# Moving branch blocks between head stages, one gate block to other banks, and one ScalarE copy ahead of a sigmoid

## The chip, the cores and the metric

One Trainium2 chip, eight cores, one launch. Every core computes 64 of the 512 tokens of the output; there is no traffic between cores, and each reads its own weights from HBM. The time is device microseconds of the slowest core. PE is the matrix engine, DVE the vector engine, ACT the scalar engine, POOL GpSimd, SP the engine that issues nearly all loads.

## The reference

```python
x = x + 0.5 * swiglu(rmsnorm(x, ffn1_norm), ffn1_w_gu, ffn1_w_down)
h = rmsnorm(x, mix_norm)
(xm, o_pre, i_pre, f_pre, qa, ka, va, qx, g_pre) = split(h @ w_in)
xc = silu(causal_conv(xm, m_conv_w, m_conv_b))
h_m = mlstm_chunkwise(headwise(xc, m_wq), headwise(xc, m_wk) * M_HD ** -0.5, headwise(xm, m_wv), ig, lf)
y_m = sigmoid(o_pre) * head_rmsnorm(h_m, m_head_norm)
y_a = head_rmsnorm(diff_attention(qa, ka, va, positions, rel_bias, lam), a_head_norm) * (1 - lam_init)
y_x = cross_attention(qx, rmsnorm(mem, mem_norm), w_mem_kv)
g = sigmoid(g_pre + b_gate)
merged = g[0] * (y_m @ w_branch_m) + g[1] * (y_a @ w_branch_a) + g[2] * (y_x @ w_branch_x)
x = x + merged @ w_out
x = x + 0.5 * swiglu(rmsnorm(x, ffn2_norm), ffn2_w_gu, ffn2_w_down)
return rmsnorm(x, final_norm)
```

The sizes: 512 tokens, width 1024, four mLSTM heads of 512, eight attention heads, four cross-attention heads over 256 memory rows, feed-forward width 2816, all in float32.

## The kernel before, in words

The work runs in one order that is written out by hand for each engine; the engines keep step by semaphores. The stages on PE are: the first feed-forward half for all 512 tokens (gate, up and down blocks); then the queries and keys of the cross-attention; then four head stages h = 0 to 3 of the mLSTM; then the differential attention; then the merge, `w_out`, and the second feed-forward half for the core's 64 tokens.

Weights come as blocks of 1 MiB, in the order of the list `BLOCKS`. SP issues their loads in that order, each into a slot of a ring (`SLOTS`, `ring()`); a load waits until the block that held the slot last is done on PE (`block_done`). A slot may also have a gate, a block after which its memory is free for the ring. In the head stages eight slots are open, so a load waits, as a rule, for the block eight loads ahead of it. The four slots at 16 to 40 KB hold `h_hl`, which the attention reads in `turn_x`; their gate is block `("bm", 5)`.

There are two kinds of block. A fill block (`xm` for the next head, `ka` in the last head stages; two a head stage, `fill_blocks`) is applied to all tokens in two tiles of 24 matmuls; before PE can use it ACT splits it (`hi`, L546) and DVE makes the remainder (`lo`, L880). An own block (all others here) is applied to the core's 64 tokens in 8 or 16 matmuls straight from the ring (`own`, L1343). Head stage h runs, on PE: first fill block; `wq`; two `o` blocks; place 0 of the branch; `wk`; place 1; four gate blocks `g` (`qa` in stage 2); place 2; second fill block, between its tiles the scores; place 3; the sum over values. The value block `wv` of a head stands in the next stage.

The dictionary `BRANCH` says which branch block stands at which place of which stage: `bx` are the four blocks of `y_x @ w_branch_x`, `bm` the eight of `y_m @ w_branch_m`. Both add up in bank 3, `bx` first; after the last `bx` DVE multiplies the bank by its gate into `merged` (`bx_used`), and `bm_block(0)` waits for that. `bm_block(2m)` waits for the rows of head m.

Two other places. In the first feed-forward half, `gate_block(i)` on PE writes banks 0 and 1 (`pair[0]`) and waits until DVE has scaled block i - 1 out of them (`gate_scaled`, L948); that scale of block 0 waits for the root of the mean square, which PE sums into bank 4 and ACT turns into `rinv`. In head stage 0, ACT copies the transposed weights of the cross-attention (`x_turns`, L698) after the sigmoid of the output gate (L745), which waits for block `("o", 0, 1)`; PE mixes the memory with the copy (`pm_sum`, L1589).

Of the kernel before, what the change touches and what calls it, by code (L numbers as in the profile page):

```python
# [20 lines left out]
D = 1024  # L21
# [41 lines left out]
GATE = {0: 2, 1: 0, 3: 1}  # L63


BRANCH = {1: [("bx", c) for c in range(4)], 2: [("bm", 0), None, ("bm", 1)], 3: [("bm", m) for m in range(2, 5)]}


def branch_at(h, place):
# [34 lines left out]
def weight_blocks():  # L104
    order = []

    def split(name, tensor, index, kts=KD, cols=COLS):
        order.append((name, tensor, index, kts, cols, True))

    def plain(name, tensor, index, kts, cols):  # L110
        order.append((name, tensor, index, kts, cols, False))

    def branch(h, place):
        name = branch_at(h, place)
        if name:
            plain(name, f"w_{name[0]}", name[1], 2, D)

    split(("gate1", 0), "gu1", 0)
    for p, (lo, hi) in enumerate(PARTS):
        for i in range(lo, hi):  # L120
            split(("up1", i), "gu1", GU + i)
            if i + 1 < GU:
                split(("gate1", i + 1), "gu1", i + 1)
        for c in range(4):
            split(("down1", p, c), f"down1_{p}", c, 2 * (hi - lo))
    split(("if", 0), "w_if", 0, KD, P)
    order.append(fill_shape(("xm", 0)))
    for c in range(4):
        plain(("qx", c), "w_qx", c, 2, D)
    order.append(fill_shape(("xm", 1)))  # L130
    for h in range(X_HEADS):
        plain(("xk", h), "w_xk", h, 2, D)
    for h in range(M_HEADS):
        if h:
            plain(("wv", h - 1), "wv", h - 1, MK, M_HD)
        f0, f1 = fill_blocks(h)
        order.append(fill_shape(f0))
        plain(("wq", h), "wq", h, MK, M_HD)
        for c in range(2):
            plain(("o", h, c), "w_o", 2 * h + c, 4, M_HD)  # L140
        branch(h, 0)
        plain(("wk", h), "wk", h, MK, M_HD)
        branch(h, 1)
        if h == 0:
            for c in range(4):
                plain(("xv", c), "w_xv", c, 4, 2 * X_HD)
        order.extend(side_blocks(h))
        branch(h, 2)
        order.append(fill_shape(f1))
        branch(h, 3)  # L150
    plain(("wv", M_HEADS - 1), "wv", M_HEADS - 1, MK, M_HD)
    for name in fill_blocks(M_HEADS):
        order.append(fill_shape(name))
    plain(("bm", 5), "w_bm", 5, 2, D)
    for half in range(2):
        plain(("va", 2 * half), "w_va", 2 * half, KD, COLS)
        plain(("va", 2 * half + 1), "w_va", 2 * half + 1, KD, COLS)
        plain(("bm", 6 + half), "w_bm", 6 + half, 2, D)
    for name in ("ba", "out"):
        for c in range(4):  # L160
            plain((name, c), f"w_{name}", c, 2, D)
    for i in range(GU + 2):
        if i < GU:
            for kh in range(2):
                plain(("gu2", i, kh), "gu2", 2 * i + kh, 4, 2 * COLS)
        if i >= 2:
            plain(("down2", i - 2), "down2", i - 2, 2, D)
    return order
# [11 lines left out]
def hi_slots():  # L180
# [4 lines left out]
    for i, n in enumerate(SPLIT):  # L185
# [9 lines left out]

SLOTS = ([(144 + 8 * i, None) for i in range(4)] + [(136, ("up1", 3)), (192, ("if", 0))]
         + [(128, ("wq", 0)), (120, ("wk", 0))] + [(176 + 8 * i, ("ka", 3)) for i in range(2)]
         + [(16 + 8 * i, ("bm", 5)) for i in range(4)]
         + [(80, ("va", 0)), (88, ("va", 0)), (48, ("va", 1)), (64, ("va", 2)), (72, ("va", 2)), (96, ("va", 2)),
            (56, ("va", 3))])  # L200

# [40 lines left out]
def build_in(nc, t, ctx):  # L242
# [137 lines left out]
    def bank(b):  # L380
        return pair[b // 2][:, b % 2, :]
# [65 lines left out]
    def done(engine, name):  # L447
        engine.wait_ge(block_done, NUMBER[name] + 1)
# [80 lines left out]
    def _(act):  # L529
# [28 lines left out]
        def rsqrt_mean(count, out, ln, src, n):  # L558
            ln_table()
            act.wait_ge(norm_summed, count)  # L560
            link(a.activation(ln, src, ACT.Ln, bias=eps_c[:, 0:1], scale=1.0 / n))
            a.activation(out, ln, ACT.Exp, scale=-0.5).then_inc(root_made, 1)
# [15 lines left out]
            x_hi(2 * g + 1)  # L578
            a.activation(sq[:, 2 * g:2 * g + 2, :], xT[:, 2 * g:2 * g + 2, :], ACT.Square).then_inc(sq_made, 1)
        ahead(("gate1", 0))  # L580
        rsqrt_mean(ROOT["ffn1"], rinv[:, :], lnv[:, :], bank(4), D)

        def bias_step(i):
            act.wait_ge(bias_summed, i + 1)
# [63 lines left out]
        def silu(x):  # L648
            h, e = divmod(x, MK)
            act.wait_ge(conv_made, x + 1)  # L650
            a.activation(xc[h % 2][:, e, :], xc[h % 2][:, e, :], ACT.Silu).then_inc(silu_made, 1)
# [64 lines left out]
        for h in range(M_HEADS):  # L716
            f0, f1 = fill_blocks(h)
            more = h + 1 < M_HEADS
            x0 = MK * (h + 1)

            def after_tile(f, j):
                if more:
                    tap3(x0 + 2 * f + j)

            if h:
                act.wait_ge(pv_ready, h)
                rows(f"p{h - 1}", bank(6)[:, COLS:])
            after_tile(0, 0)
            if h:
                head_sq(h - 1)  # L730
            if more:
                silu(x0)
            after_tile(0, 1)
            if h == 0:
                x_exps()
            done(act, ("wq", h))
            rows(f"q{h}", bank(5)[:, 0:COLS])
            if h:
                head_rms(h - 1)
            if more:  # L740
                silu(x0 + 1)
            done(act, ("o", h, 1))
            if h:
                act.wait_ge(y_tok_made, h)
            a.activation(o_f[:, :], bank(4)[:, 0:COLS], ACT.Sigmoid).then_inc(o_made, 1)  # L745
            if h == 0:
                x_turns()
                for n in range(4):
                    pm_copy(n)
            token_major(h, 0)  # L750
            done(act, ("wk", h))
            rows(f"k{h}", bank(5)[:, 0:COLS])
            token_major(h, 1)
            if h == 0:
                done(act, ("xv", 3))
                rows("yx", bank(3))
            hi_of(f1)
            token_major(h, 2)
            if h == QA_HEAD:
                done(act, ("qa", 3))  # L760
                rows("qa", bank(4))
            else:
                act.wait_ge(g_added, list(GATE).index(h) + 1)
                a.activation(g_sig[:, GATE[h], :], g_sig[:, GATE[h], :], ACT.Sigmoid).then_inc(g_sig_made, 1)
            hi_of(next_fill(h))
            after_tile(1, 0)
            token_major(h, 3)
            act.wait_ge(scored, h + 1)
            a.activation(s_row[:, :], bank(6)[:, 0:COLS], ACT.Copy).then_inc(s_row_made, 1)
            if more:  # L770
                silu(x0 + 2)
            after_tile(1, 1)
            if more:
                silu(x0 + 3)
# [91 lines left out]
    def _(dve):  # L866
# [77 lines left out]
        def scale_gate(i):  # L944
            done(dve, ("gate1", i))
            if i:
                dve.wait_ge(act_made, i)
            v.tensor_tensor(gate_s[:, :, :], pair[0][:, :, :], r_both, ALU.mult).then_inc(gate_scaled, 1)  # L948

        r_both = rinv[:, :].unsqueeze(1).to_broadcast([P, 2, S])  # L950
        dve.wait_ge(gains_loaded, 16)
# [200 lines left out]
        for h in range(M_HEADS):  # L1152
# [52 lines left out]
                taps(x0 + 3)  # L1205
            else:
                ka_copy(3)
            if h == 1:
                dve.wait_ge(g_sig_made, 1)
                done(dve, ("bx", 3))  # L1210
                v.tensor_tensor(merged[:, :], bank(3), g_sig[:, 2, :], ALU.mult).then_inc(bx_used, 1)
# [104 lines left out]
    def _(pe):  # L1316
# [110 lines left out]
            ins.then_inc(bias_summed, 1)  # L1427

        def gate_block(i):
            if i:  # L1430
                pe.wait_ge(gate_scaled, i)
                all_tokens(("gate1", i), [pair[0][:, j, :] for j in range(2)], h_hl)


        for k in range(KD):
            if k % 2 == 0:
                pe.wait_ge(first_lo_made, k // 2 + 1)
            pe.wait_ge(x_ready, k + 1)
            if k + 1 == KD:
                pe.wait_ge(sq_added, 1)  # L1440
                mm(bank(4), ones[:, :], sq[:, 0, :], start=True, stop=True).then_inc(norm_summed, 1)
            for b in range(2):
                for j in range(2):
                    c = slice(j * P, (j + 1) * P)
                    ins = product(pair[b][:, j, :], first_hi[:, k // 2, b, k % 2, c], first_lo[:, k // 2, b, k % 2, c],
                                  h_hl[:, 0, k, :], h_hl[:, 1, k, :], k == 0, k + 1 == KD)
                if k + 1 == KD:
                    ins.then_inc(block_done, 1)
# [350 lines left out]
        turn_probs(1)  # L1799
        scores(2)  # L1800
        scores(3)
        for i in range(1, 8):
            turn_x(i)
        turn_probs(2)
        turn_probs(3)
        scores(4)
        scores(5)
        bm_block(5)
        mix_x(0)
        mix_x(1)  # L1810
        turn_probs(4)
# [4 lines left out]
        mix_x(3)  # L1816
        turn_probs(6)
        turn_probs(7)
        mix_x(4)
        va_block(0, 0)  # L1820
        va_block(0, 1)
# [181 lines left out]
```

## Time and profile before

| what | value |
|---|---|
| time, median of 3 runs | 857.54 us (854.56, 857.54, 877.93) |
| the profiled execution's own time | 851.54 us |
| its span on the slowest core (core 3) | 849.4 us |
| spans of the eight cores | 838.6 to 849.4 us |
| PE busy in the span | 812.3 us (96%) |
| DVE, ACT busy | 330.7 us (39%), 279.2 us (33%) |
| moved by DMA | 166.56 MB, 196 GB/s over the span |

The span runs from the first to the last instruction of a core; the own time of the execution is 2.1 us longer than the longest span.

### The profile page before, as it was taken

What the parts mean: (1) busy time and instruction counts of PE and PEld (TensorE: products, weight loads), DVE (VectorE), ACT (ScalarE), POOL (GpSimd) and SP (SyncE); (2) the same over time, 40 slices, a digit from 0 to 9 for tenths busy, and PEclk for the clock granted to TensorE, in tenths of its full rate; (3) what the DMA queues carried; (4) which work ended last, traced back from release to release, by engine and by line L of the source; (5) the groups of instructions that cost most, each with busy time, mean ns of one, the idle gap of its engine ahead of it and who ended that gap; (6) DMA issues with size and microseconds to landing.
All of it is one profiled execution on the core that took longest, in us unless ns stands there. A gap on an engine that the chain in (4) does not pass through costs nothing.

```text
span 849.4 us, 10044 instructions; the slowest of 8 cores (838.6 to 849.4 us)
## 1 busy us (share of the span) xinstructions
PE 812.3 (96%) x4309; PEld 587.8 (69%) x4309; DVE 330.7 (39%) x457; ACT 279.2 (33%) x355; POOL 25.5 (3%) x52
## 2 busy tenths in 40 slices
PE   4999999999999999999999999899999999999995
PEld 3778878888888888887566476465664777854542
DVE  4596553334443333475661143242522244111000
ACT  5533531122222112245454235234433224323012
POOL 0100010000000000000000000000000210000000
PEclk9999999999999999999999999899999999999998
DMA  8523352222222222145866886958859849499994
GB/s 236 196 88 110 112 174 100 100 99 91 76 88 98 95 87 75 63 147 186 269 226 217 280 296 206 332 205 275 321 193 339 291 152 294 194 330 334 348 343 177
DMA packets 25595, 166.56 MB, mean 196 GB/s; under 512 B 3472, under 2 KB 4000, under 8 KB 6864
## 3 DMA queue, kind: packets, MB, share of 16 engines
q1 hardware_dynamic: 23584, 160.18, 55.0%
q0 software_dynamic: 1968, 5.75, 2.4%
q8 instruction: 34, 0.56, 0.3%
q14 instruction: 9, 0.07, 0.0%
HBM read 164.61 MB, written 1.31 MB: 195 GB/s over the span
## 4 chain that ended last, share of the span: by engine, by line
PE 85%; DMA 9%; ACT 3%; DVE 3%; issue 1%; SPq 0%; ACTq 0%; DVEq 0%
PE pair L1328 20%; PE pair L1330 20%; PE pair L1329 20%; PE pair L1343 12%; DMA w_raw<-in_w_xm 4%; DMA w_raw<-in_down 4%; PE pair L1771 3%; DVE w_lo L880 1%; ACT w_hi L546 1%; PE pair L1699 1%; DMA first_raw<-in_gu_first 1%; PE pair L1719 1%; PE pair L1589 1%; PE pair L1568 1%; PE pair L1735 1%; PE pair L1363 1%
## 5 line engine op out<-in xcount | busy, mean ns | idle before, releaser
L1328 PE MATMUL pair<-h_hl,w_hi 128*128 128x512 f32 x520 | 209.1, 402 | 7.3 <-DVE w_lo L880 6.0
L1330 PE MATMUL pair<-h_hl,w_lo 128*128 128x512 f32 x520 | 204.4, 393 | 0.0
L1329 PE MATMUL pair<-h_hl,w_hi 128*128 128x512 f32 x520 | 204.3, 393 | 0.0
L880 DVE TENSOR_TENSOR w_lo<-w_raw,w_hi 128x2048 fp32r<-128x2048 f32 (+2 forms) x45 | 99.9, 2220 | 117.8 <-ACT w_hi L546 117.6
L546 ACT ACTIVATE w_hi<-w_raw 128x2048 fp32r<-128x2048 f32 (+2 forms) x45 | 83.4, 1853 | 155.5 <-PE pair L1330 113.1
L1328 PEld LDWEIGHTS pair<-h_hl,w_hi 128*128 128x128 f32 x520 | 98.7, 190 | 36.6 <-issue 15.3
L1330 PEld LDWEIGHTS pair<-h_hl,w_lo 128*128 128x128 f32 x520 | 98.6, 190 | 21.3
L1329 PEld LDWEIGHTS pair<-h_hl,w_hi 128*128 128x128 f32 x520 | 98.9, 190 | 19.7 <-issue 0.2
L1328 PE MATMUL pair<-act_hl,w_hi 128*128 128x512 f32 x176 | 68.6, 390 | 0.0
L1329 PE MATMUL pair<-act_hl,w_hi 128*128 128x512 f32 x176 | 68.5, 389 | 0.0
L1330 PE MATMUL pair<-act_hl,w_lo 128*128 128x512 f32 x176 | 68.5, 389 | 0.0
L1343 PE MATMUL pair<-w_raw,h_own 128*64 128x512 f32 (+1 forms) x288 | 51.8, 501 | 0.0
L1343 PE MATMUL pair<-w_raw,n_f 128*64 128x256 f32 x352 | 40.3, 380 | 2.2 <-DMA w_raw<-in_gu 2.0
L1043 DVE SCALAR_TENSOR_TENSOR xc<-xm_f,par,xc 128x512 f32<-128x512 f32 x48 | 36.0, 751 | 10.9 <-ACT xc L645 9.7
L1328 PEld LDWEIGHTS pair<-act_hl,w_hi 128*128 128x128 f32 x176 | 33.0, 188 | 7.2 <-issue 0.4
L1343 PEld LDWEIGHTS pair<-w_raw,n_f 128*64 128x64 f32 x352 | 25.0, 137 | 18.7 <-issue 6.4
L1330 PEld LDWEIGHTS pair<-act_hl,w_lo 128*128 128x128 f32 x176 | 33.0, 188 | 6.9
L1329 PEld LDWEIGHTS pair<-act_hl,w_hi 128*128 128x128 f32 x176 | 33.0, 188 | 6.8
L1343 PEld LDWEIGHTS pair<-w_raw,h_own 128*64 128x64 f32 x288 | 19.7, 137 | 24.5 <-issue 20.3
L1011 DVE SCALAR_TENSOR_TENSOR xT<-pair,xT 128x512 f32<-128x512 f32 x24 | 16.5, 690 | 45.3 <-PE pair L1330 45.2
L645 ACT ACTIVATE xc<-xm_f,par 128x512 f32<-128x512 f32 x16 | 12.9, 814 | 51.8 <-DVE xm_f L1037 51.8
L1771 PE MATMUL pair<-a_T,x_tok 128*128 128x256 f32 x128 | 28.6, 381 | 0.9 <-DVE a_T L1234 0.9
(283 smaller groups left out, 802.7 us busy)
## 6 DMA issues: line engine op xcount, KB each, us to landing
w_raw<-in_gu SPq DMA_DIRECT2D x42, 1024.0 KB, 9.3
w_raw<-in_down SPq DMA_DIRECT2D x19, 1024.0 KB, 16.8
w_raw<-in_w_g SPq DMA_DIRECT2D x12, 1024.0 KB, 7.8
w_raw<-in_w_xm SPq DMA_DIRECT2D x8, 1024.0 KB, 11.6
w_raw<-in_w_o SPq DMA_DIRECT2D x8, 1024.0 KB, 15.2
w_raw<-in_w_bm SPq DMA_DIRECT2D x8, 1024.0 KB, 12.3
w_raw<-in_w_qx SPq DMA_DIRECT2D x4, 1024.0 KB, 5.7
w_raw<-in_w_xk SPq DMA_DIRECT2D x4, 1024.0 KB, 8.6
```

Of the source, the lines that this page charges most:

```text
L546: a.activation(w_hi[hi_slot][:, 0:kts * cols], w_raw[slot][:, 0:kts * cols], ACT.Copy)\
L645: a.activation(xc[h % 2][:, e, :], xm_f[h % 2][:, e, 3:3 + S], ACT.Identity, bias=pcol("m_conv_b", x), scale=pcol("m_conv_w", 16 * 3 + x)) ...
L880: v.tensor_tensor(w_lo[slot][:, w], w_raw[slot][:, w], w_hi[HI[i][0]][:, w].bitcast(F32), ALU.subtract)\
L1011: v.scalar_tensor_tensor(out=xT[:, m, :], in0=bank(4 + m % 4), scalar=0.5, in1=xT[:, m, :], op0=ALU.mult, op1=ALU.add).then_inc(x_added, 1)
L1043: ins = v.scalar_tensor_tensor(out=xc[h % 2][:, e, :], in0=xm_f[h % 2][:, e, tap:tap + S], scalar=pcol("m_conv_w", 16 * tap + x), in1=xc[h ...
L1328: mm(out, wh, xh, start=first, stop=False)
L1329: mm(out, wh, xl, start=False, stop=False)
L1330: return mm(out, wl, xh, start=False, stop=last)
L1343: ins = mm(out[half_rows(half), :], tile, w[:, k, half, :], start=first and k == 0, stop=last and k == kts - 1, tile_position=(0, half * Q))
L1363: ins = nc.tensor.transpose(bank(7)[:, j * P:(j + 1) * P], src[:, j * P:(j + 1) * P], ident)
L1568: ins = mm(bank(3)[half_rows(half), p * MEM:(p + 1) * MEM], qk_x[:, 2 * p + half, k, :], mem_f[:, k, :], start=k == 0, stop=k == KD - 1, t ...
L1771: ins = mm(bank(1 - n % 2)[:, j * COLS:(j + 1) * COLS], x_tok[:, st, k * P:(k + 1) * P], a_T[half][:, st, :, :].rearrange("p h q -> p (h q ...
```

## The change

Three edits. The `bx` and `bm` blocks move to other places: `bx` from stage 1 alone to stages 1 and 2, `bm` 0 to 2 from stages 2 and 3 to stage 3, `bm` 3 and 4 from stage 3 into the attention, and `bm` 5 further back in it; the order of the loads and the gate of four slots follow, and so does the place of `merged` on DVE. Gate block 1 of the first feed-forward half goes to banks 4 and 5, without its wait, and the sum of squares goes from bank 4 to bank 6. On ACT `x_turns` goes ahead of the wait and the sigmoid.

```diff
-BRANCH = {1: [("bx", c) for c in range(4)], 2: [("bm", 0), None, ("bm", 1)], 3: [("bm", m) for m in range(2, 5)]}
+BRANCH = {1: [None, None, ("bx", 0), ("bx", 1)], 2: [None, ("bx", 2), None, ("bx", 3)],
+          3: [None, ("bm", 0), ("bm", 1), ("bm", 2)]}
...
-    plain(("bm", 5), "w_bm", 5, 2, D)
+    for m in range(3, 6):
+        plain(("bm", m), "w_bm", m, 2, D)
...
-         + [(16 + 8 * i, ("bm", 5)) for i in range(4)]
+         + [(16 + 8 * i, ("bm", 4)) for i in range(4)]
...
-        rsqrt_mean(ROOT["ffn1"], rinv[:, :], lnv[:, :], bank(4), D)
+        rsqrt_mean(ROOT["ffn1"], rinv[:, :], lnv[:, :], bank(6), D)
...
+            if h == 0:
+                x_turns()
             done(act, ("o", h, 1))
             if h:
                 act.wait_ge(y_tok_made, h)
             a.activation(o_f[:, :], bank(4)[:, 0:COLS], ACT.Sigmoid).then_inc(o_made, 1)
             if h == 0:
-                x_turns()
                 for n in range(4):
                     pm_copy(n)
...
-            v.tensor_tensor(gate_s[:, :, :], pair[0][:, :, :], r_both, ALU.mult).then_inc(gate_scaled, 1)
+            v.tensor_tensor(gate_s[:, :, :], pair[2 if i == 1 else 0][:, :, :], r_both, ALU.mult).then_inc(gate_scaled, 1)
...
-            if h == 1:
+            if h == 2:
                 dve.wait_ge(g_sig_made, 1)
                 done(dve, ("bx", 3))
                 v.tensor_tensor(merged[:, :], bank(3), g_sig[:, 2, :], ALU.mult).then_inc(bx_used, 1)
...
         def gate_block(i):
-            if i:
+            if i > 1:
                 pe.wait_ge(gate_scaled, i)
-                all_tokens(("gate1", i), [pair[0][:, j, :] for j in range(2)], h_hl)
+            all_tokens(("gate1", i), [pair[2 if i == 1 else 0][:, j, :] for j in range(2)], h_hl)
...
-                mm(bank(4), ones[:, :], sq[:, 0, :], start=True, stop=True).then_inc(norm_summed, 1)
+                mm(bank(6), ones[:, :], sq[:, 0, :], start=True, stop=True).then_inc(norm_summed, 1)
...
-        for i in range(1, 8):
+        for i in range(1, 4):
             turn_x(i)
+        bm_block(3)
+        for i in range(4, 8):
+            turn_x(i)
+        bm_block(4)
         turn_probs(2)
         turn_probs(3)
         scores(4)
         scores(5)
-        bm_block(5)
         mix_x(0)
         mix_x(1)
...
         turn_probs(6)
         turn_probs(7)
+        bm_block(5)
         mix_x(4)
```

## Rows read from the trace of the kernel before

**Rows 1.** The page's list of busy time, share of the span, instructions.

```profile
PE 812.3 (96%) x4309; PEld 587.8 (69%) x4309; DVE 330.7 (39%) x457; ACT 279.2 (33%) x355; POOL 25.5 (3%) x52
```

**Rows 2.** Spans of two cores and their granted clock.

```profile
core 0: 838.6 us, clock 0.998
...
core 3: 849.4 us, clock 0.990
```

**Rows 3.** Waits of PE on core 3: us in total, times, longest.

```profile
PE pair L1328 <- DVE w_lo L880: 6.0, 4, 3.0
PE pair L1343 <- DMA w_raw<-in_gu: 2.0, 2, 1.6
...
PE pair L1771 <- DVE a_T L1234: 0.9, 1, 0.9
PE pair L1756 <- ACT x_tok L785: 0.9, 1, 0.9
```

**Rows 4.** Timeline of PE, core 3: start, us, operation, idle before it.

```profile
38.50 0.50 PE L1328 MATMUL pair<-h_hl,w_hi 128*128 128x512 f32 x1 [1.28 <-DVE gate_s L948]
...
49.62 1.12 PE L1466 MATMUL pair<-pos_r,sign_row 1*128 1x512 f32 x2
...
459.58 7.17 PE L1589 MATMUL pair<-x_T,mem_tok 128*128 128x256 f32 x32 [1.22 <-ACT x_T L698]
...
487.17 0.47 PE L1328 MATMUL pair<-h_hl,w_hi 128*128 128x512 f32 x1 [1.89 <-DVE w_lo L880]
...
538.98 1.89 PE L1343 MATMUL pair<-w_raw,yx 128*64 128x512 f32 x8
543.84 0.76 PE L1328 MATMUL pair<-h_hl,w_hi 128*128 128x512 f32 x1 [2.97 <-DVE w_lo L880]
...
652.33 0.47 PE L1328 MATMUL pair<-h_hl,w_hi 128*128 128x512 f32 x1 [0.95 <-DVE w_lo L880]
```

**Rows 5.** Chain that ended last, core 3, head stage 1: start, us, what.

```profile
526.23 13.21 DMA w_raw<-in_w_xm
539.46 1.92 ACT w_hi L546
541.40 2.30 DVE w_lo L880
```

**Rows 6.** Stretches of core 3: busy times, granted clock, DMA share, GB/s.

```profile
474.00:478.00 4.00, 4.00 (x34) 2.25 (x32) 0.00 (x0) 0.60 (x1) 0.95 (x1) 1.00 1.02 283
526.00:530.00 4.00, 4.00 (x32) 2.45 (x32) 0.42 (x1) 3.02 (x5) 0.00 (x0) 1.00 1.02 322
542.00:546.00 4.00, 2.16 (x5) 1.81 (x6) 2.29 (x2) 0.63 (x1) 0.00 (x0) 0.62 1.02 340
546.00:552.00 6.00, 6.00 (x20) 4.71 (x20) 1.59 (x1) 1.91 (x1) 0.00 (x0) 0.69 1.00 333
750.00:770.00 20.00, 18.14 (x121) 7.54 (x118) 3.72 (x8) 4.47 (x10) 0.00 (x0) 1.00 1.00 321
790.00:810.00 20.00, 20.00 (x146) 10.16 (x144) 1.40 (x4) 2.14 (x8) 0.00 (x0) 1.00 0.99 345
```

**Rows 7.** Timeline of ACT, core 3, end of the first o blocks.

```profile
457.36 1.28 ACT L745 ACT_TABLE_LOAD   x1
...
458.93 0.59 ACT L698 ACTIVATE x_T<-pair 128x512 f32<-128x512 f32 x1
```

**Rows 8.** Timeline of DVE, core 3, product of the first gate and up blocks.

```profile
47.57 1.22 DVE L985 TENSOR_TENSOR act_f<-gate_s,pair 128x1024 f32<-128x1024 f32 x1
```

**Rows 9.** Timeline of SP's queue, core 3: first load of the last stage, store.

```profile
734.67 14.72 SPq L471 DMA_DIRECT2D w_raw<-in_gu  x6
...
845.88 1.26 SPq L476 DMA_DIRECT2D out<-y_out  x2
```

**Rows 10.** The same of core 0.

```profile
722.19 14.72 SPq L471 DMA_DIRECT2D w_raw<-in_gu  x6
...
835.17 1.28 SPq L476 DMA_DIRECT2D out<-y_out  x2
```

## The prediction

> **What bounds the kernel now.** First the page's list of busy time: PE is busy 812.3 us, 96% of the span [rows 1], so the most that any reordering can give on this core is the 37 us in which PE is idle, plus what a lower clock costs. Second the spans by core: core 0 ends at 838.6, core 3 at 849.4 [rows 2]. All eight cores run the same instructions, so those 10.8 us are something that the slow cores meet and the fast ones don't. Third the waits of PE on core 3: 6.0 us of it is for `w_lo`, the split of a fill block, and 0.9 and 0.9 are in the attention [rows 3]; gate block 1 waits 1.28 for DVE's scale and the memory mix 1.22 for ACT's copy [rows 4]. These five lines are the ground on which the change can earn anything.
>
> The `w_lo` wait, place by place [rows 4]: 1.89 us in head stage 0, 2.97 in stage 1, 0.95 in stage 3 (the rest of the 6.0, some 0.2, in stage 2). The chain says what stands behind it in stage 1 [rows 5]: the load of the fill block is issued at 526.23 and takes 13.21 us to land, then ACT's copy 1.92, then DVE's 2.30, then PE. In those microseconds the DMA engines are full: share 1.02, 322 GB/s [rows 6], so one block of 1 MiB takes 1.049 MB / 322 GB/s = 3.26 us, while PE uses up an own block in 1.89 [rows 4]. A long run of own blocks therefore puts the loads behind, by 1.4 us each, and the fill block at the end of the run waits. After the wait of 2.97 the granted clock is 0.62 over 542 to 546 and 0.69 over 546 to 552 [rows 6], that is part of the time at 1.2 GHz in place of 2.4: 4 x 0.38 + 6 x 0.31 = 3.4 us.
>
> The last stage matters for whether a gain arrives. Its 33 loads (22 of `gu2`, 11 of `down2`) are 34.6 MB; at 345 GB/s with the DMA engines full [rows 6] they take 100.3 us, and from the first of these loads to the store there are 845.88 - 734.67 = 111.2 us on core 3 [rows 9] and 835.17 - 722.19 = 113.0 on core 0 [rows 10]. PE waits there only 2.0 us for the `gu` loads [rows 3]. So DMA and PE are nearly level at the end: a gain ahead of it counts only if the first `gu` load is issued earlier too.
>
> **The change, part by part.** *Gate block 1 on its own banks.* PE loses the wait of 1.28, and the block begins at 38.50 - 1.28 = 37.2. DVE's scale of block 0 stays where it is, since it needs `rinv`. What is late next: the block's 48 matmuls and the spread of the positions behind them end at 49.62 + 1.12 = 50.7 [rows 4], then at 49.4; up block 1 follows and waits for `act_f`, which is made at 47.57 + 1.22 = 48.8 [rows 8]. Covered by 0.6 us; if the cover is gone, at most the 1.3 is lost. The sum in bank 6 costs nothing: its matmul and its reader are the same. Gain 1.3.
>
> *The ACT copy ahead of the sigmoid.* Now the table load (1.28) at 457.36 and the sigmoid come first and the copy starts at 458.93 [rows 7]. Ahead of them it starts near 457.4 and ends 0.59 later, at 458.0; PE is in the second `o` block until 459.58 - 1.22 = 458.4 [rows 4], so it finds the copy made. What is delayed is the table load and the sigmoid, by 0.6, to about 459.5; queued behind them is the first copy of the mixed memory, and PE delivers that only after a quarter of its 7.17 us, at 458.4 + 1.8 = 460.2. Gain 1.2.
>
> *Branch blocks, the mLSTM stages.* No matmul is added or lost, only places and loads move. Between the two fill blocks stage 1 now runs 11 own blocks and will run 9 (`bx` 0 and 1 behind, 2 and 3 gone to stage 2); stage 2 goes from 10 to 9, stage 3 from 11 to 10. The second fill block's load is still eight loads behind the one whose end releases it (the first `o` block in place of `bx` 0), and between that release and PE's need lie seven own blocks, as before. What differs is the queue: from the end of the first fill block on, five loads were issued up to and including the fill's, and will be three. Two loads fewer bring the landing 2 x 3.26 = 6.5 us forward, and PE comes 2 x 1.89 = 3.8 earlier: net 2.7 of the 2.97, so about 0.3 stays. One block fewer in stages 2 and 3 is worth 1.4 each, more than the 0.2 and 0.95 there. The 1.89 of stage 0 lies ahead of every moved block and stays. Together 6.0 falls to some 2.2: gain 3.8 (bounds: 2.5 if the landing is no better than 2 us, 4.1 if nothing stays). With the wait goes the low clock behind it, 3.4 (bounds 0 and 3.4; I take 3.4, since on core 0, with no such wait, the mean clock is 0.998 against 0.990 [rows 2]).
> Who else is moved: DVE's `merged` (one 128x512 product) goes to the end of stage 2, where PE still has the sum over values to do; `bm` 0, which waits for it, comes half a stage later. The loads of `bx` 2, 3 and `bm` 0 to 2 are issued at least seven own blocks or a fill block ahead of use. SP issues in order, so a late one would hold all behind it; none is.
>
> *Branch blocks, the attention.* It takes in `bm` 3 and 4, 3.8 us that stage 3 gives up: no net time. But `bm` 3 among the `turn_x` steps gives ACT 1.9 us where PE waited 0.9 for `x_tok`, and `bm` 5 ahead of `mix_x(4)` does so for the 0.9 on `a_T` [rows 3]. Where `bm` 5 stood it covered DVE's two sums behind `turn_probs(3)`; the two score matmuls, 1.7 us, are still there for it. Gain 1.8 (bounds 0.9 and 1.8).
>
> *The last stage.* Its first loads wait for `va` block 0, ahead of which all of `bm` 3 to 5 stand before and after, and the slots of the later loads are released by the same blocks as before. So it moves as a whole, and its length is that of core 3, 111.2, up to that of core 0, 113.0: 0 to 1.8 us longer, I take 0.9.
>
> Sum on core 3: 1.3 + 1.2 + 3.8 + 3.4 + 1.8 - 0.9 = 10.6, so the span goes from 849.4 to 838.8; core 0 gains 1.3 + 1.2 + 1.8 = 4.3 and ends near 834, no longer far from it. The execution's own time goes from 851.5 to 840.9, a ratio of 0.9875. The median of the runs shown is 857.54, 6 us over that execution; times 0.9875 it is 846.8, and the lowest run, 854.56, gives 843.9. I say **846**.
>
> **The rivals.** *The waits for fill blocks stay* (the landing is set by something other than the own blocks ahead). For it: the wait of stage 0 is there with no branch block near it. Against: the same loads on core 0 make no wait. Then only 4.3 is gained: 847.2 for this execution, some 853 in the median.
> *The last stage takes the gain back.* Core 0 runs 12.5 us ahead of core 3 into it [rows 9, 10]; if the cores come into step, all demand full rate at once. At 321 GB/s, as over 750 to 770, in place of 345 [rows 6], its loads take 107.8 us, 7.5 more: 848.4 here, 854 in the median. Against: at 345 over 790 to 810 the DMA share is 0.99, with the other cores loading too.
> *Slower.* The same mechanism at the rate of 474 to 478, 283 GB/s at full share, where the cores are nearly in step [rows 6]: 122.2 us for the last loads, 22 more, some 863 here and 869 in the median. It decides from 34.6 MB / (100.3 + 11.5) us = 310 GB/s: below that the whole gain is gone.
> The Trainium skill, page HBM Reference, section Specifications, says that two cores of a pair share a domain's bandwidth, some 358 GB/s each when both stream. The 345 of both cores shown agrees, and by that rule cores in step would keep it; an estimate by its figure is 97 us for the last loads, so it speaks against the slower case.
> *More than forecast*: the stage 0 wait and its low clock go as well, some 3.5 more, 843.
>
> **How the numbers follow.** The forecast has 0.67, the waits that stay 0.13, the last stage 0.09, slower 0.03, more 0.08. The forecast's own range is 842 to 850 by its bounds and by which run the ratio is laid on. The range of 838 to 857 takes in the smaller-gain rivals and the gain on top of the profiled execution, and leaves out the slower case. Within 2% of 857.54 (about what a measurement of this kernel can tell from no change) is 840.4 to 874.7: faster 0.10, same 0.87, slower 0.03.
>
> **What would show it.** In the profile after: no wait of PE on `gate_s` L948 nor on `x_T` L698; one `w_lo` wait near 1.9 on core 3 and little else; no waits on `x_tok` and `a_T`; the first `gu` load near 723, with 111 to 113 us from it to the store; a spread of the cores of 5 us or less. Wrong would be: a `w_lo` wait over 1 us in stages 1 to 3, a wait in front of `bm` 0 or `bm` 3, or more than 115 us behind the first `gu` load.

## The result, and the profile after

The changed kernel takes 846.6 us in the median (844.39 to 847.85), against 854.56 and 857.54 of the kernel before; ratio 0.9861, interval 0.9811 to 0.991. (Executions in which one die granted a clearly lower clock than the other are left out of all ratios, and before's two others, 877.93 and 882.09, were of that kind.) The forecast was 846, from a ratio of 0.9875. So the time came out as forecast, and it is within the 2% that count as no change here. The profile says that it did so partly for another reason. In the two profiled executions the span falls by 3.7 us only, from 849.4 [rows 2] to 845.7, where the sum promised 10.6.

First the page of the slowest core after (core 4): PE's busy time, and the GB/s of the 40 slices, the last stage in the last five.

```profile
span 845.7 us, 10043 instructions; the slowest of 8 cores (836.5 to 845.7 us)
...
PE 811.1 (96%) x4309; PEld 586.8 (69%) x4309; DVE 330.6 (39%) x457; ACT 278.4 (33%) x355; POOL 25.5 (3%) x52
...
GB/s 250 172 101 111 113 174 100 99 93 77 86 94 100 100 88 75 63 150 187 248 249 182 305 310 165 337 195 285 312 197 331 272 163 342 227 332 342 342 341 172
```

PE's work is as before [rows 1]; the last stage draws 332 to 342 GB/s until its loads are done, never the 283 of the rival "slower". Then the spans of all cores:

```profile
core 0: 838.2 us, clock 0.997
core 1: 844.1 us, clock 0.996
core 2: 843.0 us, clock 0.997
core 3: 838.1 us, clock 0.996
core 4: 845.7 us, clock 0.993
core 5: 838.9 us, clock 0.997
core 6: 842.3 us, clock 0.997
core 7: 836.5 us, clock 0.996
```

One core of each pair (0 and 1, 2 and 3, ...) still ends 5 to 7 us behind the other; before it was 8 to 10, and other cores were behind (1, 3, 5, 7 before; 1, 2, 4, 6 now). So core 4 is what answers to core 3 of before. Its waits of PE (us in total, times, longest):

```profile
PE pair L1331 <- DVE w_lo L883: 4.3, 2, 3.2
...
PE pair L1616 <- ACT xm_tok L657: 1.8, 2, 0.9
```

Against [rows 3]: `a_T` and `x_tok` are gone, as are `gate_s` and `x_T` of [rows 4], on every core. `w_lo` has two waits left of four. And there is a line that before did not have: 1.8 us for `xm_tok`, in two waits of 0.9, the same on all eight cores. PE's timeline of core 4 gives the places (idle before an operation in brackets):

```profile
486.45 0.77 PE L1331 MATMUL pair<-h_hl,w_hi 128*128 128x512 f32 x1 [3.20 <-DVE w_lo L883]
...
528.64 0.66 PE L1616 MATMUL pair<-cst,xm_f 128*128 128x128 f32 x4 [0.89 <-ACT xm_tok L657]
...
580.08 0.66 PE L1616 MATMUL pair<-cst,xm_f 128*128 128x128 f32 x4 [0.89 <-ACT xm_tok L657]
...
644.01 0.47 PE L1331 MATMUL pair<-h_hl,w_hi 128*128 128x512 f32 x1 [1.07 <-DVE w_lo L883]
```

The waits of stages 1 and 2 for the fill block are gone. Stage 0's has grown from 1.89 [rows 4] to 3.20, and stage 3 keeps 1.07 (0.8 to 1.5 on the slower cores). What ACT does ahead of the new wait stands in its own timeline, core 4, head stage 1:

```profile
521.39 1.28 ACT L715 ACT_TABLE_LOAD   x1
522.69 0.26 ACT L715 ACTIVATE smalls<-pair,eps_c 128x1 f32<-128x1 f32 x1
522.97 1.28 ACT L716 ACT_TABLE_LOAD   x1
524.26 0.20 ACT L716 ACTIVATE smalls<-smalls 128x1 f32<-128x1 f32 x1
524.48 1.28 ACT L653 ACT_TABLE_LOAD   x1
525.77 0.63 ACT L653 ACTIVATE xc<-xc 128x512 f32<-128x512 f32 x1
526.42 1.28 ACT L749 ACT_TABLE_LOAD   x1
527.72 0.38 ACT L749 ACTIVATE o_f<-pair 128x256 f32<-128x256 f32 x1
528.00 0.59 ACT L657 ACTIVATE xm_tok<-pair 128x512 f32<-128x512 f32 x1
```

From 521.39 ACT has no gap: four table loads of 1.28, 5.1 us in all, two for the norm's root (L715, L716), one for `silu` (L653) and one for the sigmoid (L749), and only then the copy that PE's transposes wait for (they reuse its banks). PE gets there at 528.64 - 0.89 = 527.75. In the kernel before, ACT's row is the same at this place. PE's timeline of core 3, head stage 1, and then ACT's copy:

```profile
524.30 1.89 PE L1343 MATMUL pair<-w_raw,yx 128*64 128x512 f32 x8
...
528.86 0.60 PE L1613 MATMUL pair<-cst,xm_f 128*128 128x128 f32 x4
```

```profile
527.55 0.59 ACT L655 ACTIVATE xm_tok<-pair 128x512 f32<-128x512 f32 x1
```

A branch block in the first place of the stage, 1.89 us, kept PE away until 528.86, and the copy was made at 527.55 + 0.59 = 528.14. The change leaves that place empty. It does so in stage 3 too, but there the row has three table loads and not four, since no `silu` is due, and no such wait shows.

The Trainium skill, page ScalarE: Activation LUTs, section What ACT_TABLE_LOAD costs, puts a switch of tables at 1283 ns for the load and some 1380 ns for a drain. The load agrees with the 1.28 here; a drain does not show: the sigmoid's load starts 0.02 us after the end of `silu`, and four switches with their activations fit into 6.3 us (521.39 to 527.72), where by the page's figures they alone would take some 10.6, an estimate.

The granted clock of core 4 around the wait of stage 0 (columns as in [rows 6]):

```profile
482.00:486.00 4.00, 1.24 (x6) 0.14 (x2) 1.99 (x1) 2.40 (x2) 0.00 (x0) 0.95 1.00 328
486.00:490.00 4.00, 3.55 (x9) 2.81 (x9) 1.56 (x4) 2.10 (x2) 0.00 (x0) 0.50 0.96 334
490.00:494.00 4.00, 4.00 (x14) 3.21 (x13) 2.29 (x1) 0.43 (x1) 0.00 (x0) 0.70 1.01 346
```

After PE has idled, the granted clock falls to 0.50, that is 1.2 GHz, and then 0.70, part of the time there: (1 - 0.50) x 4 + (1 - 0.70) x 4 = 3.2 us, 3.4 with the 0.95 ahead. Core 3 of before had a low clock in stage 0 too:

```profile
486.00:490.00 4.00, 2.83 (x9) 2.31 (x10) 2.28 (x4) 1.02 (x2) 0.00 (x0) 0.79 0.98 313
490.00:494.00 4.00, 4.00 (x15) 3.17 (x15) 2.29 (x1) 1.52 (x1) 0.00 (x0) 0.78 0.99 348
```

That is 1.7 us, and with the 3.4 of stage 1 [rows 6] it makes 5.1, against 3.4 after. Other cores of before lost clock at a place that the prediction did not look at, the attention. Core 4, behind its wait of 0.87 us for `x_tok` at 690.77:

```profile
692.00:696.00 4.00, 4.00 (x17) 3.50 (x17) 1.28 (x2) 1.35 (x2) 0.00 (x0) 0.50 0.93 244
696.00:700.00 4.00, 4.00 (x12) 1.16 (x10) 2.10 (x10) 1.15 (x3) 0.00 (x0) 0.69 0.02 6
```

In stretches of 4 us, five of the eight cores of before (1, 2, 4, 5, 6; not 3) lose 1.7 or 3.4 us there. The wait alone does not make it, since all eight cores have the wait. In the changed kernel, without the wait, no core loses anything there.

Last, SP's queue on core 4, first load of the last stage and the store, and the same of core 0:

```profile
729.77 14.72 SPq L473 DMA_DIRECT2D w_raw<-in_gu  x6
...
842.26 1.28 SPq L478 DMA_DIRECT2D out<-y_out  x2
```

```profile
720.61 14.72 SPq L473 DMA_DIRECT2D w_raw<-in_gu  x6
...
834.80 1.28 SPq L478 DMA_DIRECT2D out<-y_out  x2
```

That is 112.5 us on core 4 and 114.2 on core 0, where before had 111.2 [rows 9] and 113.0 [rows 10]. Core 4 after against core 3 before, station by station:

| station | before, core 3 | after, core 4 | earlier by |
|---|---|---|---|
| memory mix starts | 459.58 | 457.55 | 2.0 |
| fill block of stage 0 starts | 487.17 | 486.45 | 0.7 |
| first `gu` load issued | 734.67 | 729.77 | 4.9 |
| store issued | 845.88 | 842.26 | 3.6 |

### The profile page after: what moved, and what is told of

It reads as the page before. It is cut to its first block, busy times and chain, and to the rows that moved or that the text cites. A ratio compares the mean times of both kernels' runs of the same rounds, so it can differ in the third digit from the quotient of the medians.

```text
span 845.7 us, 10043 instructions; the slowest of 8 cores (836.5 to 845.7 us)
## 1 busy us (share of the span) xinstructions
PE 811.1 (96%) x4309; PEld 586.8 (69%) x4309; DVE 330.6 (39%) x457; ACT 278.4 (33%) x355; POOL 25.5 (3%) x52
## 4 chain that ended last, share of the span: by engine, by line
PE 85%; DMA 8%; ACT 3%; DVE 2%; issue 1%; SPq 0%; ACTq 0%; DVEq 0%
PE pair L1331 20%; PE pair L1332 19%; PE pair L1333 19%; PE pair L1346 14%; DMA w_raw<-in_down 4%; PE pair L1774 3%; DMA w_raw<-in_w_xm 1%; DMA w_raw<-in_w_ka 1%; DMA w_raw<-in_gu 1%; DMA first_raw<-in_gu_first 1%; PE pair L1702 1%; PE pair L1759 1%; PE pair L1592 1%; PE pair L1571 1%; PE pair L1722 1%; PE pair L1738 1%
```

## The experiments

A single time says little here, since the slowest core of the eight sets it and which one is slowest changes. So each row below takes every execution of a kernel apart into pairs of cores and gives the median span of the pair's faster and of its slower core, at one level of mean granted clock only. Resampled by executions, the difference of two rows has a 95% interval of some 0.5 to 1.1 us to either side.

| kernel | mean clock of both cores | pairs | faster core | slower core |
|---|---|---|---|---|
| before | 0.985 and over | 68 | 842.2 | 851.5 |
| `two_small` | 0.985 and over | 39 | 841.3 | 849.0 |
| changed (`after_again`) | 0.985 and over | 30 | 837.3 | 843.2 |
| `copy_late` | 0.985 and over | 26 | 838.8 | 844.1 |
| `token_first` | 0.985 and over | 40 | 835.5 | 842.0 |
| before | 0.95 to 0.97 | 35 | 862.5 | 870.6 |
| `cover_back_2` | 0.95 to 0.97 | 21 | 855.7 | 860.9 |
| `fill_first_2` | 0.95 to 0.97 | 18 | 857.3 | 860.9 |
| `slots_early_2` | 0.95 to 0.97 | 22 | 856.5 | 861.4 |
| `all_three_2` | 0.95 to 0.97 | 22 | 855.3 | 858.0 |

The upper five are from one chip, the lower five from another, so rows are compared within a half. All kernels but `two_small` are the changed kernel with the edit shown.

**The changed kernel again** (`after_again`).

> The changed kernel once more, as the base of the others on this chip. Both theories: 844 to 848 us, ratio to before 0.982 to 0.991. Theory A (one core of each pair sharing memory gets less bandwidth and sets the time): in each pair (0,1), (2,3), (4,5), (6,7) one core waits 2.5 to 3.2 us for w_lo in head stage 0 and the other under 1.2, and their spans differ by 4 to 8 us; which of the two it is may change. Theory B (the wait of stage 0 is accidental): the waits of stage 0 fall on no fixed one of a pair. New wait of PE for xm_tok: twice 0.9 us on all eight cores by both.

845.73 to 853.9 us; ratio 0.9916 (0.9846 to 0.9986). By pairs it gains 4.9 on the faster core and 8.3 on the slower. In its trace one core of each pair waits 2.35 to 3.14 us for `w_lo` in stage 0 and the other at most 0.39, as theory A has it.

**The two small edits alone** (`two_small`): the kernel before with

```
-            v.tensor_tensor(gate_s[:, :, :], pair[0][:, :, :], r_both, ALU.mult)
+            v.tensor_tensor(gate_s[:, :, :], pair[2 if i == 1 else 0][:, :, :], r_both, ALU.mult)
...
+            if h == 0:
+                x_turns()
             done(act, ("o", h, 1))
```

(and bank 6 for the sum); the branch blocks stay where they were.

> The kernel before with the two small edits alone (gate block 1 on banks 4 and 5, ACT's copy ahead of the sigmoid), branch blocks where they were. Both theories: the waits on gate_s (1.3) and on x_T (1.2) are gone on all cores, no wait on xm_tok. Theory A: the slow core of each pair gives back the 1.2 in its stage 0 wait for w_lo, which goes from 1.3 to 1.9 before to 2.5 to 3.2, and keeps the stage 1 wait of 2.4 to 3.2: ratio 0.997 to 1.000. Theory B: the gains add, stage 0 stays at 1.3 to 1.9, and the ratio is 0.995 to 0.998.

Ratio 0.9975 (0.991 to 1.0041); by pairs 0.9 and 2.5 us. The waits on `gate_s` and `x_T` are gone, no wait on `xm_tok` has come, and `a_T` and `x_tok` keep their 0.9 each: so the last three belong to the branch blocks. Its trace holds a second thing, core 4's waits for the fill blocks of stages 0, 1 and 3:

```profile
484.03 0.47 PE L1329 MATMUL pair<-h_hl,w_hi 128*128 128x512 f32 x1 [3.33 <-DVE w_lo L881]
...
539.32 0.47 PE L1329 MATMUL pair<-h_hl,w_hi 128*128 128x512 f32 x1 [3.24 <-DVE w_lo L881]
...
648.57 0.47 PE L1329 MATMUL pair<-h_hl,w_hi 128*128 128x512 f32 x1 [2.66 <-DVE w_lo L881]
```

With the branch blocks at their old places the total is 9.6 us here, not the 6.0 of [rows 3]. So the moved branch blocks did not make stage 0's 3.20: 3.33 stands here too. Whether the two small edits did is open, since they bring PE to stage 0 earlier than its load. For it: the slower cores wait there 1.3 to 1.9 us before and 2.3 to 3.3 in the four traces with both edits at this clock (`two_small`, `token_first` and two of the changed kernel). Against it: by pairs the slower core gains the full 2.5, and the profiled execution of before, 851.54 us, was the shortest of all its executions, so it may have met less of these waits than others; there is no second trace of before.

The branch blocks are the rest of the change. From `two_small` to `after_again` they are worth 4.0 on the faster core and 5.8 on the slower, new waits included. In this trace all eight cores have a low clock in the attention, 1.7 or 3.4 us, which no core has in the changed kernel.

**The copy back behind the sigmoid** (`copy_late`).

```
-            if h == 0:
-                x_turns()
             done(act, ("o", h, 1))
...
             if h == 0:
+                x_turns()
```

> The changed kernel without the edit on ACT: the copy of the transposed weights stands behind the sigmoid again. Both: the wait on x_T, 1.2 us, is back on all cores. Theory A: on the slow core of each pair the stage 0 wait for w_lo falls from 2.5 to 3.2 to 1.3 to 2.0, and its span is that of the changed kernel within 1 us; the fast core of a pair is 1.2 later. Theory B: the stage 0 wait stays at 2.5 to 3.2 on some core and the slowest core is 1.2 us later, ratio to before 0.987 to 0.993.

PE's memory mix on core 0 waits again:

```profile
456.75 7.17 PE L1591 MATMUL pair<-x_T,mem_tok 128*128 128x256 f32 x32 [1.21 <-ACT x_T L700]
```

Ratio 0.9897 (0.9874 to 0.992). The pairs lose 1.5 and 0.9 us against the changed kernel, so by the spans the copy's 1.2 arrives at the end, in the main on slower cores too. On these the wait of stage 0 is 2.0 to 3.0 us, 2.4 in the mean, against 2.75 in `after_again`: by the traces a later wait eats some 0.4 of it, not the whole that theory A has.

**The token copy ahead of the sigmoid** (`token_first`), in stages 1 to 3:

```
+            if h:
+                token_major(h, 0)
             done(act, ("o", h, 1))
...
-            token_major(h, 0)
+            if h == 0:
+                token_major(h, 0)
```

> The changed kernel, but in head stages 1 to 3 ACT copies the first token tile (xm_tok) ahead of the output gate's sigmoid and its table load. Both: the two waits of 0.9 us on xm_tok are gone. Theory A (they come from the branch block that no longer stands ahead of the token turns and covered four table loads of ACT): nothing else takes their place on the fast cores ahead of the attention, span there 1 to 2 us shorter up to the first load of gu2; the slow cores keep 0.8 to 1.5 us in stage 3 and may wait up to 1 more there; ratio to before 0.980 to 0.989, 1 to 2 us below the changed kernel. Rival: PE then waits as long for o_f in front of the gate blocks (bank 4), and the time stays.

Ratio 0.9921 (0.9871 to 0.9971). The waits on `xm_tok` are gone, and a smaller one for the sigmoid's result stands in their place, core 5:

```profile
PE pair L1348 <- ACT o_f L751: 0.4, 1, 0.4
```

The pairs gain 1.8 and 1.2 us, about 1.8 - 0.4 = 1.4. The ratio, no lower than `after_again`'s 0.9916, does not show it: in six of the eleven executions that it rests on one pair has a clock of 0.976 to 0.98. The new wait was a true cost of the change, and its cause is the order of ACT's work.

**A branch block back in the first place** (`cover_back`, and again as `cover_back_2`).

```
-BRANCH = {1: [None, None, ("bx", 0), ("bx", 1)], 2: [None, ("bx", 2), None, ("bx", 3)],
-          3: [None, ("bm", 0), ("bm", 1), ("bm", 2)]}
+BRANCH = {1: [("bx", 0), None, None, ("bx", 1)], 2: [("bx", 2), None, None, ("bx", 3)],
+          3: [("bm", 0), None, ("bm", 1), ("bm", 2)]}
```

> The changed kernel with the same number of branch blocks in each head stage, but one of them at place 0 (between the second o block and the token turns): bx 0 in stage 1, bx 2 in stage 2, bm 0 in stage 3, and bm 1 at place 2. Theory (the new waits of 0.9 us on xm_tok in two stages come from the empty place 0, where a block of 1.9 us covered four table loads of ACT): no wait on xm_tok, none on o_f; the faster core of each pair of cores that share memory (0,1), (2,3), (4,5), (6,7) gains 1.8 us on the changed kernel's 837.6, and the slower one 1 to 2 on its 843.1. Rival (the wait is of ACT's total work, wherever the blocks stand): the waits stay or go to g_sig or s_row, and the spans stay.

> The changed kernel with a branch block back in the first place of head stages 1 to 3 (the others stay where the change put them), again, since all cores of the chip before granted 0.91 and PE there waited for next to no load. Theory A (the missing 1.8 us is ScalarE's four table loads, which the empty first place uncovers): at the full clock no wait on xm_tok, and the faster core of a pair 1 to 2 us under the 837.6 of the changed kernel. The slower core gains less, since the own blocks between the two fill blocks are as many as in the changed kernel: w_lo waits as there, 3.5 to 4.3 in total. Theory B (the place is free because the loads need it): w_lo waits of stages 1 and 2 come back, 1 us or more each on slower cores, and the slower core is no faster than 843. Where the clock is again near 0.91, nothing of this can be told but the wait on xm_tok.

The first time every core of the chip granted 0.908 to 0.922 of the clock, and the spans (880.2 to 891.8; ratio 0.988, 0.982 to 0.994) can't be held against the targets. Again, at 0.96, no core waits on `xm_tok`. Core 5, ACT and then PE:

```profile
542.78 1.28 ACT L749 ACT_TABLE_LOAD   x1
544.08 0.38 ACT L749 ACTIVATE o_f<-pair 128x256 f32<-128x256 f32 x1
544.36 0.59 ACT L657 ACTIVATE xm_tok<-pair 128x512 f32<-128x512 f32 x1
```

```profile
541.10 1.89 PE L1346 MATMUL pair<-w_raw,yx 128*64 128x512 f32 x8
...
545.66 0.60 PE L1616 MATMUL pair<-cst,xm_f 128*128 128x128 f32 x4
```

ACT's table loads are there as before; PE, held for 1.89 us by the branch block `yx`, comes at 545.66, after the copy's end at 544.95. The `w_lo` waits of stages 1 and 2 don't come back: core 5 has 2.40 in stage 0 and 1.69 in stage 3 and no other. On the same chip and at the same clock `slots_early_2`, with the place empty, has as much: 3.0 to 3.7 us on its slower cores, against 3.0 to 4.1 here. So theory B, that the place had to be empty for the loads' sake, falls at this clock, and the missing cover was the cause of the wait.

**The fill block's load ahead of the side loads** (`fill_first`, `fill_first_2`): f1's load is taken out of the order and put in front of the stage's first side load.

```
+        f1 = NUMBER[fill_blocks(h)[1]]
+        order.remove(f1)
+        order.insert(order.index(NUMBER[side_blocks(h)[0][0]]), f1)
```

> The changed kernel with the load of each head stage's second fill block issued ahead of the four g or qa loads that PE uses before it. Theory (the wait of stage 0 on the slower core of a pair is a queue of loads, with the 4.2 us of splitting behind the landing): the w_lo waits of stages 0 and 3 (2.5 to 3.2 and 0.8 to 1.5) go to zero, at most 1.5 us of waiting for the last g load takes their place, the low clock behind them goes; the slower core gains 2 to 4 us on 843.1, the faster 0 to 0.5 on 837.6; spans of a pair within 4 us of each other. Rival (bandwidth of the slower core in that stretch is the bound, whatever the order): the wait moves to the g loads in full, gain under 1.

> The changed kernel with the load of a stage's second fill block issued ahead of the four side loads, at the full clock this time. Theory A (the wait is the queue ahead of that load): the w_lo wait of stage 3 and the one of stage 0 shrink below 1 us on the slower cores, which then end 2 to 4 us earlier than 843; the faster cores stay at 837.6. Theory B (the wait is lack of bandwidth over the whole stage): the wait moves to the blocks whose loads were passed (waits for w_raw or for their split), and the slower core's span stays within 1 us of 843.

The first, at 0.906 to 0.923 of the clock (ratio 0.9894, 0.9847 to 0.9941), could not tell the theories apart. At 0.96 no core has a `w_lo` wait left in any stage. Core 1, the slower of its pair:

```profile
PE pair L1360 <- DMA w_raw<-in_down: 3.2, 4, 1.2
PE pair L1360 <- DMA w_raw<-in_gu: 2.7, 3, 1.3
PE pair L1630 <- ACT xm_tok L671: 1.8, 2, 0.9
```

The queue ahead of that load was the cause, as theory A has it, and the slower core comes within 3.0 us of the faster (5.8 in the changed kernel, 5.4 in `cover_back_2`). But the slower core ends no earlier than that of `cover_back_2`, which waits 3.0 to 4.1 us for `w_lo` and nothing for `xm_tok`. Since the end of the `xm_tok` wait is worth some 1.2 there (`token_first`), the moved load is worth about as much (an estimate, from another chip and clock), less than the 2 to 4 expected. Part of the rest is met at the loads of the last stage: the slower cores 1 and 2 wait 5.9 and 5.1 us for `gu2` and `down2`, cores 0, 3 and 5 of `cover_back_2` 3.9 to 4.8.

**Earlier slots for the last stage** (`slots_early`, `slots_early_2`).

```
-         + [(80, ("va", 0)), (88, ("va", 0)), (48, ("va", 1)), (64, ("va", 2)), (72, ("va", 2)), (96, ("va", 2)),
+         + [(80, ("bm", 5)), (88, ("bm", 5)), (48, ("va", 1)), (64, ("bm", 6)), (72, ("bm", 6)), (96, ("bm", 6)),
```

> The changed kernel with five ring slots released earlier, where their old contents are last read: two after bm 5 in place of va 0, three after bm 6 in place of va 2. Theory (the last stage is bound by its 33 loads from the moment slots are free): the first gu load is issued 5 us earlier, the DMA engines have no idle stretch ahead of va 2, the waits of PE for gu and down loads fall from 5 to 6 us to 2 to 4, and both cores of a pair gain 2 to 4 us: 834 to 836 and 839 to 841. Rival (the loads run dry later, at the slots that ba and out free, or PE bounds the stage): the first load is earlier, the store is not, gain 0 to 1.

> The changed kernel with five slots of the last stage handed on by the last branch blocks instead of the attention's va blocks, so that its first loads may be issued some us earlier, at the full clock this time. Theory A (the last stage is bound by its 34.6 MB of loads): the first gu load is issued 2 us or more earlier, the waits for gu and down loads (4.4 to 6.4 us) shrink by 2 to 4 and the span with them, on faster and slower cores alike. Theory B (PE's rate binds, and the loads only keep step): the loads are issued earlier, the waits shrink by under 1 and the spans stay within 1 us of 837.6 and 843.

Ratios 0.989 (0.9829 to 0.9951) at 0.91 and 0.9909 (0.9852 to 0.9965) at 0.96. SP's queue of core 3, a slower core, and for comparison that of core 5 in `cover_back_2`:

```profile
742.22 19.89 SPq L473 DMA_DIRECT2D w_raw<-in_gu  x6
857.57 1.27 SPq L478 DMA_DIRECT2D out<-y_out  x2
```

```profile
745.27 14.72 SPq L473 DMA_DIRECT2D w_raw<-in_gu  x6
...
857.28 1.26 SPq L478 DMA_DIRECT2D out<-y_out  x2
```

The first load goes out 3 us earlier, and the stage is 115.4 long in place of 112.0: the store doesn't come earlier. The waits for `gu2` and `down2` on the slower cores (0, 3, 4, 7) are 2.7 to 3.9, about 1 less. By pairs, 856.5 and 861.4 stand 0.8 and 0.5 over `cover_back_2`, which has no `xm_tok` wait; that wait is worth 1.8 and 1.2, so the earlier slots may be worth 0.7 to 1.0. That is near theory B and far from A's 2 to 4: the 34.6 MB of loads alone are not what binds the last stage at this clock.

**All three together** (`all_three`, `all_three_2`): the edits of `token_first`, `fill_first` and `slots_early`.

> The changed kernel with ACT's token copy ahead of the sigmoid in stages 1 to 3, the fill load ahead of the four side loads, and the five slots released earlier. If the three are worth what they are alone and add: faster core of a pair 831 to 834, slower 834 to 838, time 838 to 842 us, ratio to before 0.975 to 0.983. Rival (the end is bound by DMA from the first gu load on, so that what is won ahead of it is waited for at the end): PE's waits for gu and down loads grow to over 6 us and the slower core stays above 839.

> The changed kernel with the first token copy ahead of the sigmoid, the second fill block's load ahead of the side loads, and the earlier slots, at the full clock this time. If the three gains add, the slower core ends near 843 - 1.5 - 2 - 2 = 837.5 and the execution near 840, 1.8% to 2% under the kernel before in fast runs; if only the token copy counts, 842 for the slower core, 845 for the execution.

At 0.906 to 0.916 it is no better than its parts (ratio 0.9894, 0.9834 to 0.9954). At 0.96 it takes 860.64 and 861.59 us against 872.47 to 875.57 of before, ratio 0.9858 (0.9804 to 0.9913); no core waits for `w_lo` or `xm_tok`. That ratio is no lower than the changed kernel's 0.9861 on its own chip. The slowest core:

```profile
PE pair L1362 <- DMA w_raw<-in_w_g: 0.7, 1, 0.7
...
PE pair L1362 <- ACT o_f L765: 0.4, 1, 0.4
```

The 0.7 for `w_g` is a load that was passed; `fill_first_2`, where PE comes later by the `xm_tok` waits, has no such wait. Its slower core ends 2.9 to 3.4 us below those of the three other variants in the lower half, as it would if the parts add. It was not run beside the changed kernel on one chip; the changed kernel's own gain on slower cores, 8.3, against its 870.6 - 858.0 = 12.6 would put it some 4 us ahead, an estimate across chips and clocks.

## Why the prediction was right, and where it was not

The time was right. The sum behind it named the waits that went, left out one cost and was too large for the execution to which it was applied.

- *Gate banks 1.3 and copy 1.2*: both waits left every core, and the copy alone, put back, costs 1.5 and 0.9. Together they are worth 2.5 us by pairs on the slower core, as forecast, but 0.9 on the faster (0.0 to 2.1; `two_small`). From core 3 before to core 4 after PE is 2.0 earlier at the memory mix and 0.7 earlier behind the wait of stage 0. That this wait stays at 1.89 was taken over from before; whether it grew because PE came earlier is open.
- *Waits for fill blocks, 3.8*: the wait of stage 1 went to 0 (0.3 was to stay). Stage 3 was said to go, at 1.4 a block; it kept 1.07, and the text had named over 1 us in stages 1 to 3 as the mark of an error. The term was mis-sized by the core and the trace that it was read from. Core 3's 0.95 is the least of the four slower cores of before (up to 2.17), and in `two_small` stage 3 waits 2.66, which less 1.07 is 1.6, near the 1.4 of the working. In the profiled pair of executions the total fell by 1.7, in `two_small` against the changed kernel by 9.6 - 4.3 = 5.3.
- *Low clock, 3.4*: mis-sized. It went in stage 1 as forecast, but stage 0's, 1.7 before, which the sum did not count, is 3.4 after, so 5.1 - 3.4 = 1.7 came. Nor does the low clock follow from the length of a wait alone: after the change cores 2 and 6 waited 2.69 and 2.48 us in stage 0 and lost nothing, while core 1 waited 2.73 and lost 1.7.
- *"No matmul is added or lost, only places and loads move"*: this is the step that failed. It asked what the moved blocks do to the loads, and not what each had been covering at the place that it left. The attention's `bm` 5 was asked that question; the first place of the stages was not. There the end of ACT's row of table loads, 5.1 us, came to light: 0.9 us of wait in each of stages 1 and 2, 1.8 in all, on every core. `cover_back` and `token_first` take it away from two sides.
- *Attention, 1.8*: both waits are gone, on all cores. For core 3 that is right. On other cores it was too small: the low clock behind the `x_tok` wait, 1.7 or 3.4 us, went as well. That may be why the faster cores, for which the moved blocks were to bring 1.8, got 4.0 by pairs; no run changes the attention alone.
- *Last stage 0.9 longer*: 1.3 from core 3 to core 4. Over the slower cores the mean goes from 110.9 to 113.6, 2.7, over the faster from 112.6 to 113.7, 1.1. The term was mis-sized by 0.4 here, by 1.8 in the mean of the slower cores. It stayed under the 115 named, and the rival that it takes the whole gain back did not come.
- *The marks*: the first `gu` load went out at 729.77 on core 4, not near 723 (720.0 to 721.9 on the faster cores), and the cores are spread over 9.2 us, not 5.

For the slowest core of the two profiled executions the terms as measured are 2.0 up to the memory mix, 1.7 for `w_lo`, 1.7 of clock, 1.8 in the attention, less 1.8 for `xm_tok` and 1.3 in the last stage: 4.1, with 3.7 found; 0.4 has no name. The forecast of 10.6 was 6.9 too high there. What made up for it is the base. The ratio was laid on the median, 6 us above the profiled execution. Other executions of before probably have longer waits for fill blocks, of the kind that the change removes: `two_small`'s trace has them, but before has no second one. Against a typical slower core, 851.5, the gain is 8.3, and 9.5 with the `xm_tok` waits taken out (`token_first`, 842.0). So the agreement to 0.6 us is in part luck, and better than the reasoning was.

## What to carry to other kernels

Ask of every block that is moved not only whom it will delay at its new place, but which engine's work it had hidden at its old one: unbroken stretches of another engine there, such as several table loads in a row, are the ones to look for. Where cores share a memory and one falls behind, look at several executions and all cores before the wait of one is taken as the size of a gain, and look for a low clock behind short waits too. A load that ends a wait can be moved forward in its queue without moving the work around it, but only part of the time that it frees reaches the end.

## What the runs showed of the hardware

- The two cores of a pair are unequal within an execution, and which is ahead changes from one to the next. The distance is less where there are fewer waits for loads: 8.8 us before and 5.8 after the change at the full clock (medians), and at 0.96 7.2 before and 3.0 without any wait for a fill block (`fill_first_2`). The Trainium skill, page HBM Reference, section Specifications, says that the two cores share a domain's bandwidth; the pairing agrees with it, and the 332 to 342 GB/s of the last slices lie under its figure of 358 for each. Shorter stretches lie above it (428 over 712 to 716 us on core 2 of before); what the other core drew then, no row shows. Nothing here shows why one core of the two gets its data earlier.
- The granted clock differs by chip and by die, down to pairs: 0.997, near 0.96 and near 0.93 in the mean, and 0.90 to 0.92 on every core of one chip. There the waits for `w_lo` are shorter: in `cover_back` four cores have none, and cores 0, 3, 4 and 6 have 0.5 to 1.7 us. The variants' gain nevertheless stays 1.1% to 1.2% there. Which waits of before it then comes from, no trace of before at that clock shows.
- A low clock also stands behind waits of under 1 us: core 4 of before, at 0.50 and 0.69 over 692 to 700 us, behind a wait of 0.87.
